# A decoder layer with product-key experts: 64 expert rows during the queries, head selections in pairs afterwards, two more row buffers

**Profiler page.** How to read it: one execution, slowest core, us unless ns; L and a number is a source line. 1 busy time by engine, 2 the same in 40 slices (tenths; PEclk the granted TensorE clock), 3 DMA queues, 4 the chain that set the end, 5 groups by cost and what they waited for, 6 DMA issues and landing times.

```text
span 3748.5 us, 30238 instructions
## 1 busy us (share of the span) xinstructions
PE 3282.9 (88%) x11390; PEld 2132.4 (57%) x11390; DVE 2441.7 (65%) x3688; ACT 368.1 (10%) x817; POOL 1341.7 (36%) x1003
## 2 busy tenths in 40 slices
PE   3798888899988789499999999999799998989980
PEld 3743333376654688356888888888444443434430
DVE  5537999935761349868998754444655655656669
ACT  0112222202221100201000000000000000000000
POOL 0004666601000013212228888887322323333333
PEclk9899989996559999799999999999899999999995
DMA  9632222248635778677999999999999999999995
GB/s 283 217 115 89 68 67 90 68 135 275 219 103 179 265 268 305 238 260 306 399 420 378 383 379 375 383 373 364 415 419 416 419 416 417 420 417 419 419 419 225
DMA packets 377937, 1108.41 MB, mean 296 GB/s; under 512 B 62865, under 2 KB 264129, under 8 KB 272449
## 3 DMA queue, kind: packets, MB, share of 16 engines
q0 software_dynamic: 119872, 574.80, 39.7%
q1 hardware_dynamic: 257920, 531.68, 39.1%
HBM read 1068.48 MB, written 37.93 MB: 295 GB/s over the span
## 4 chain that ended last, share of the span: by engine, by line
DMA 28%; POOL 13%; PE 12%; DVE 10%; issue 4%; ACT 0%; DVEq 0%; PEldq 0%; POOLq 0%
DMA resid<-in_expert_v,picks 13%; DMA region_b<-in_expert_v,picks 11%; POOL gmat L1415 9%; PE ps L1251 6%; PE ps L1278 5%; DMA region_b<-in_expert_u,picks 3%; POOL region_b L1408 3%; DVE region_b L1599 3%; DVE area L1616 2%; DMA wring<-in_w_qp 1%; POOL wring L1408 1%; DVE small L1476 1%; POOL resid L1408 1%; PE ps L1235 0%; DMA resid<-in_expert_u,picks 0%
## 5 line engine op out<-in xcount | busy, mean ns | idle before, releaser
L1300 PE MATMUL ps<-area,wring 128*128 128x256 f32 x4096 | 884.3, 380 | 0.6 <-ACT resid L1351 0.6
L1300 PEld LDWEIGHTS ps<-area,wring 128*128 128x128 f32 x4096 | 780.3, 191 | 104.4 <-ACT resid L1351 0.8
L1616 DVE SCALAR_TENSOR_TENSOR area<-region_b,small,area 128x2048 f32<-128x2048 f32 x167 | 392.4, 2351 | 263.3 <-DMA region_b<-in_expert_v,picks 259.6
L1599 DVE CUSTOM_DVE_ANT_0 region_b<-region_b,ps 128x2048 f32<-128x2048 f32 x171 | 386.8, 2286 | 230.5 <-DMA region_b<-in_expert_u,picks 229.5
L1408 POOL DMA_INDIRECT region_b<-in_expert_u,picks x211 | 239.6, 1136 | 830.5 <-DVE hidden L1599 444.8
L1312 PE MATMUL ps<-wring 128*128 128x512 f32 x1024 | 452.9, 605 | 58.7 <-DVE wring L1647 50.2
L1312 PE MATMUL ps<-wring,area 128*128 128x512 f32 x1024 | 446.1, 599 | 26.9 <-DVE area L1647 26.9
L1415 POOL DMA_INDIRECT gmat<-small,picks x256 | 403.5, 1576 | 78.1 <-issue 77.8
L1408 POOL DMA_INDIRECT region_b<-in_expert_v,picks x169 | 221.3, 1309 | 485.7 <-DVE area L1616 426.9
L1312 PEld LDWEIGHTS ps<-wring 128*128 128x128 f32 x1024 | 198.8, 195 | 312.4 <-issue 275.4
L1312 PEld LDWEIGHTS ps<-wring,area 128*128 128x128 f32 x1024 | 196.7, 193 | 276.1 <-issue 245.1
(11 more groups left out here) (278 smaller groups left out, 3428.5 us busy)
## 6 DMA issues: line engine op xcount, KB each, us to landing
wring<-in_expert_ut SPq DMA_DIRECT2D x128, 1024.0 KB, 8.6
wring<-in_expert_v SPq DMA_DIRECT2D x128, 1024.0 KB, 9.1
wring<-in_w_ada SPq DMA_DIRECT2D x48, 2048.0 KB, 9.4
wring<-in_w_in SPq DMA_DIRECT2D x16, 2048.0 KB, 9.2
wring<-in_w_out SPq DMA_DIRECT2D x16, 2048.0 KB, 9.2
wring<-in_w_qp SPq DMA_DIRECT2D x16, 2048.0 KB, 15.3
gmat<-zero POOLq DMA_DIRECT2D x16, 1024.0 KB, 16.2
resid<-in_x SPq DMA_DIRECT2D x8, 1024.0 KB, 12.3
```

The source lines that it names most:

```text
L1300: mm = pe.matmul(ps[:, 4 + a % 4, 0:DT], w[:, k, :], h2T_rest[:, k, P:3 * P], start=(k == 0), stop=(k == KD - 1))
L1599: dve.tensor_tensor_reduce(gather_buf[b], gather_buf[b], h2[t] if r < FROM_PSUM else h2_psum, 1.0, 0.0, ALU.mult, ALU.add, hiddens[t][:, s ...
L1616: ins = dve.scalar_tensor_tensor(a, gather_buf[b], coef[:, s:s + 1], a, ALU.mult, ALU.add)
```

**Timings so far.**

| | before |
|---|---|
| time, median of 3 runs | 3753.16 us (3751.63 to 3754.7) |
| the profiled execution's own time | 3750.67 us |
| its span | 3748.5 us |
| PE busy | 3282.9 us (88%) |
| VectorE busy | 2441.7 us (65%) |
| GpSimd busy | 1341.7 us (36%) |
| ScalarE busy | 368.1 us (10%) |
| bytes moved by DMA | 1108.41 MB, mean 296 GB/s |

**Task.**

```python
def _peer(h, w_qp, sub_keys, expert_u, expert_v):
    B, S, D = h.shape                      # 1, 512, 2048
    T = B * S
    t = h.reshape(T, D)
    q = (t @ w_qp).reshape(T, PEER_HEADS, 2, PEER_SUB_DIM)
    s = jnp.einsum('thic,ikc->thik', q, sub_keys,
                   preferred_element_type=jnp.float32)
    top_s, top_i = lax.top_k(s, PEER_TOPK)
    cand = top_s[:, :, 0, :, None] + top_s[:, :, 1, None, :]
    best_s, best = lax.top_k(cand.reshape(T, PEER_HEADS, PEER_TOPK * PEER_TOPK), PEER_TOPK)
    i0 = jnp.take_along_axis(top_i[:, :, 0], best // PEER_TOPK, axis=-1)
    i1 = jnp.take_along_axis(top_i[:, :, 1], best % PEER_TOPK, axis=-1)
    experts = i0 * PEER_N_KEYS + i1
    gates = jax.nn.softmax(best_s, axis=-1)
    ...
        u = expert_u[ec]
        v = expert_v[ec]
        act = jax.nn.gelu(jnp.einsum('td,thkd->thk', tc, u,
                                     preferred_element_type=jnp.float32), approximate=False)
        return jnp.einsum('thk,thkd->td', gc * act, v.astype(jnp.float32))
```

**Patch.** While the queries of tiles 1 to 3 run, VectorE takes 64 rows (40 to 103) and selects nothing. The 24 selections of tiles 1 to 3 then follow in four groups of six, (2,h), (3,h), (2,h+1), (3,h+1), (1,h), (1,h+1), with three rows behind each. Before, the eight selections of tile 1 came first, with five rows behind each, and those of tiles 2 and 3 after them. Two further buffers are used up to row 229, in places that later hold the dense gates: one from row 0, one from row 62. The former fifth and sixth are now opened at rows 106 and 186. The scatters begin at row 132 (before 121), the gates are first read back at row 262 (252), and piece q is weighted at row 272 + 14q (262 + 14q). The softmax of tile 1 gets its own storage, and ScalarE's exponentials stand at other places among its GELUs.

```diff
--- before.py
+++ after.py
@@ -1066,7 +1066,7 @@
 
         stream = [ring_a[0], ring_a[1], ring_b[0]]
         NSTREAM = len(stream)
-        gather_buf = [region_b[:, D * n:D * (n + 1)] for n in range(NB)] + [ring_b[1], resid[:, 3, :]]
+        gather_buf = [region_b[:, D * n:D * (n + 1)] for n in range(NB)] + [ring_b[1], resid[:, 3, :], kc[:, K_MASK:K_MASK + D], area[:, D:2 * D]]
         flat_piece = [ring_c[0], ring_c[1], area[:, 10240:12288], area[:, 14336:16384]]
         piece = [z.rearrange("p (a t) -> p a t", a=LEN) for z in flat_piece]
         gate_piece = [z.rearrange("p (a t) -> p a t", a=LEN) for z in (area[:, D:2 * D], kc[:, K_MASK:K_MASK + D])]
@@ -1092,10 +1092,11 @@
         X_AT = (3 * SLOTS, 4 * SLOTS + 1)
         ITEMS = 4 * SLOTS + 2
         STORE0 = 396
-        FIFTH, SIXTH = 90, 172
+        OPEN = {0: (0, ITEMS), 1: (0, ITEMS), 2: (0, ITEMS), 3: (0, ITEMS),
+                NB: (106, ITEMS), NB + 1: (186, ITEMS), NB + 2: (0, 230), NB + 3: (62, 230)}
         buffer, before, uses, held = [], [], [], {}
         for r in range(ITEMS):
-            free = [b for b in range(NB + (r >= FIFTH) + (r >= SIXTH)) if not (X_AT[0] < r < STORE0 + 8 and held.get(b) == X_AT[0])]
+            free = [b for b, (lo, hi) in OPEN.items() if lo <= r < hi and not (X_AT[0] < r < STORE0 + 8 and held.get(b) == X_AT[0])]
             b = min(free, key=lambda z: held.get(z, -1))
             buffer.append(b)
             before.append(held.get(b))
@@ -1104,13 +1105,18 @@
 
         FROM_PSUM = 40
         h2_psum = ps[:, 0:4, :].rearrange("p a b -> p (a b)")
-        SCATTER, SCATTERS = 121, 2 * SLOTS
-        GATE_LOAD = 252
-        MULT_AT = tuple(262 + 14 * q for q in range(PIECES))
+        SCATTER, SCATTERS = 132, 2 * SLOTS
+        GATE_LOAD = 262
+        MULT_AT = tuple(272 + 14 * q for q in range(PIECES))
+
+        held_last = [max(r for r in range(ITEMS) if buffer[r] == b) for b in (NB + 2, NB + 3)]
+        PAIRS = [[(2, h), (3, h), (2, h + 1), (3, h + 1), (1, h), (1, h + 1)] for h in range(0, PH, 2)]
+        SELECT = [(0, h) for h in range(PH)] + [z for pair in PAIRS for z in pair]
+        BEST = (0, 2, 0, 1)
 
         def picked_by(t, h):
 
-            return {0: 0, 1: 8, 2: 16, 3: 16}[t] + (h + 1 if t < 2 else 2 * h + t - 1)
+            return SELECT.index((t, h)) + 1
 
         with ExitStack() as six:
             def sem6(name):
@@ -1125,12 +1131,12 @@
             topi = sb6("topi", [P, 2 * PH, TOPK], U32)
             top = sb6("top", [P, 2 * PH, TOPK])
             topf = sb6("topf", [P, 2, TOPK])
-            bests = sb6("bests", [P, 2, PH, TOPK])
+            bests = sb6("bests", [P, 3, PH, TOPK])
             besti = sb6("besti", [P, PH, TOPK], U32)
             half_u = sb6("half_u", [P, 2, TOPK], U32)
             half_f = sb6("half_f", [P, 2, TOPK])
             side = sb6("side", [P, 2, TOPK])[:, :, :]
-            gsum = sb6("gsum", [P, 2, PH, 1])[:, :, :, :]
+            gsum = sb6("gsum", [P, 3, PH, 1])[:, :, :, :]
             hiddens = [sb6(f"hidden{n}", [P, SLOTS])[:, :] for n in range(2)]
 
             mix_ps = sem6("mix_in_psum")
@@ -1152,7 +1158,7 @@
             gate_e = sem6("gate_exp")
             gate_ok = sem6("dense_gates_ready")
             picked = sem6("head_experts_picked")
-            row_in = [sem6(f"row_in{b}") for b in range(NB + 2)]
+            row_in = [sem6(f"row_in{b}") for b in range(NB + 4)]
             row_used = sem6("row_used")
             hid_ok = sem6("hidden_ready")
             act_ok = sem6("gelu_ready")
@@ -1374,12 +1380,12 @@
                         if j == 0 and p >= KEEP:
                             act.wait_ge(piece_st[p % KEEP], 16 * (p // KEEP))
                         act.activation(piece[p % KEEP][:, j, :], ps[:, 4 + a % 4, 0:DT], ACT.Gelu).then_inc(s_ok, 1)
-                        if a == 2:
-                            gate_exponentials(1, slice(1, 2), slice(0, PH))
-                        if a in (20, 32, 44, 56):
-                            n = (20, 32, 44, 56).index(a)
-                            gate_exponentials(2 + n, slice(0, 2), slice(2 * n, 2 * n + 2))
-                        if a == 64:
+                        if a in (15, 29, 42, 56):
+                            n = (15, 29, 42, 56).index(a)
+                            gate_exponentials(1 + n, slice(0, 2), slice(2 * n, 2 * n + 2))
+                        if a == 62:
+                            gate_exponentials(5, slice(2, 3), slice(0, PH))
+                        if a == 68:
                             gelu(0)
                     gelu(1)
                     for n, t in enumerate((0, 1, 2, 3)):
@@ -1397,6 +1403,8 @@
                             pool.wait_ge(panel_used, first["end"] - 1)
                         elif b == NB + 1:
                             pool.wait_ge(picked, 4 * PH)
+                        elif b == NB + 3:
+                            pool.wait_ge(tr_ok, 4 * 3)
                         if r == X_AT[0] or r == X_AT[1]:
                             t = X_AT.index(r)
                             pool.wait_ge(x1_st, 16 * TT)
@@ -1435,6 +1443,7 @@
                             pool.wait_ge(tr_ok, 4 * 3)
                             for n in range(2):
                                 pool.wait_ge(scattered[n], 16 * SLOTS)
+                            pool.wait_ge(row_used, max(held_last) + 1)
                             load_gates(0)
                             load_gates(1)
                         for q, at in enumerate(MULT_AT[:-2]):
@@ -1535,7 +1544,7 @@
 
                     def largest_sums(t, h):
 
-                        best = bests[:, t % 2]
+                        best = bests[:, BEST[t]]
                         s = cand[:, 0].rearrange("p a b -> p (a b)")
                         v(dve.max(best[:, h, 0:8], s))
                         v(dve.max_index(besti[:, h, 0:8], best[:, h, 0:8], s))
@@ -1732,26 +1741,20 @@
                     assert done[0] == FROM_PSUM
                     dve.wait_ge(ev_ok, 4 * TT)
                     turn_to(0)
-                    for h in range(PH):
-                        choose_head(1, h)
-                        rows(5)
-                    gates_ask(slice(1, 2), slice(0, PH))
-                    for h in range(PH):
-                        choose_head(2, h)
-                        if h == 0:
-                            rows(5)
-                            gates_finish(1, slice(1, 2), slice(0, PH), 1)
-                        else:
-                            rows(2)
-                            if h % 2 == 1 and h > 1:
-                                gates_finish(h // 2 + 1, slice(0, 2), slice(h - 3, h - 1), 2)
+                    rows(64)
+                    for k, pair in enumerate(PAIRS):
+                        for n, (t, h) in enumerate(pair):
+                            choose_head(t, h)
                             rows(3)
-                        choose_head(3, h)
-                        rows(5)
-                        if h % 2:
-                            gates_ask(slice(0, 2), slice(h - 1, h + 1))
-                    rows(17)
-                    gates_finish(5, slice(0, 2), slice(6, 8), 2)
+                            if n == 3:
+                                gates_ask(slice(0, 2), slice(2 * k, 2 * k + 2))
+                            if n == 0 and k:
+                                gates_finish(k, slice(0, 2), slice(2 * k - 2, 2 * k), 2)
+                    gates_ask(slice(2, 3), slice(0, PH))
+                    rows(5)
+                    gates_finish(4, slice(0, 2), slice(6, 8), 2)
+                    rows(10)
+                    gates_finish(5, slice(2, 3), slice(0, PH), 1)
                     rows(X_AT[0] + 5 - done[0])
                     close_norm(0)
                     rows(ITEMS - done[0])
```

**Effect.** New time over old: 1.0065, so slower.

| | before | after |
|---|---|---|
| time, median | 3753.93 us | 3780.54 us |
| ratio to before, 95% interval | | 1.0065 (1.0053 to 1.0077) |
| span of the profiled execution | 3748.5 us | 3777.1 us |
| u stream on TensorE | 1769 to 2653 us | 1859 to 2743 us |
| first and last scatter starts | 1963 and 2608 us | 1974 and 2645 us |

A forecast was written before the change was run, and what follows sets the result against it. The DMA engines were taken as the bound, with room only in the query stage; about 18 rows of lead, worth 45 us of bytes at 418 GB/s, gave 3753 - 45 = 3708 us, between 3680 and 3742.

The forecast's parts named there:

- The rows of the query stage: Query stage, 1585 to 1766 us: without selections 3.4 us a row, about 52 rows by 1766 in place of 33.
- The query panels "taking their part": Query stage: the panels' part of the DMA traffic is allowed for in the estimated 3.4 us a row.
- the forecast mechanism: Query stage: more rows use the DMA room left at a share of 0.76 (286 GB/s), a lead of 19.
- The scatters: Scatter stretch: 5.0 us a row from row 132, near 1925 us, ending near 2580 where before near 2607.
- The selections, 5.2 us a row: After row 104, to about 2195 us: 24 selections with three rows each, 5.2 us a row against 4.0.
- the lead: Rows ahead of the kernel before: 19 by 1766 us, about 18 remaining when the scatters end near 2580.
- From there on everything is paced by bytes: After the scatters: 18 rows x 1.05 MB at 418 GB/s is 45 us.
- The rival that was named: Selections fall behind, ScalarE's exponentials hold GELUs and TensorE, second stream starts late: 3768 us; chance of slower 0.06.
- The two added buffers: Query stage: the two extra buffers only make the faster rows there possible.

**Why the prediction was wrong.**

The prediction was a gain of 45 us. The kernel became 27 us slower, 3780.54 us against 3753.93. The main cause is that GpSimd, which takes its work in a fixed order, stood still twice behind TensorE's progress, 60.7 us for a row buffer and 30.8 us for the first gates, and TensorE was late because the unbroken gathers crowded out its query panels. With both places moved, and the panels as late as ever, the kernel took 3728.0 us, 52 us less.

**The rows of the query stage: right, and more than forecast.** 19 rows more than before were expected by 1766 us at 3.4 us a row. It was 62 against 33, near 3 us a row. Part of this was taken from the query panels, as the next step shows.

**The query panels "taking their part": the step that failed.** The sum took TensorE's queries to end at 1766 us as before. But the gathers' queue and the panels' queue got the DMA engines by turns of one packet, as their counts say, 7851 packets of 8 KB beside 7872 of 1 KB between 1600 and 1780 us. With the gathers hardly pausing, their queue moved 64.29 MB and the panels' 8.06 MB in that time, a panel took 76.6 us from issue to landing in place of 15.4, and TensorE waited 88 us for its query weights in place of 9. The u stream, the dense pass over table u, started at 1859 us in place of 1769. Before, the selections between the rows had left pauses in which the panels came through. With the query panels cut to an eighth of their bytes (14.7 MB less, other queries and other experts) the u stream started at 1775.5 us. The kernel before was unchanged by this edit (3757.5 us, ratio 1.0003), and the changed kernel fell from 3780.5 to 3697.0 us, 60 us below the other. That holds two effects at once, panels on time and up to 35 us for 14.7 MB less in a stage whose DMA engines are full, so it is no measure of the lateness alone. It shows that the forecast mechanism, rows moved into unused DMA time, does bring a gain when nothing waits behind the panels.

**The scatters: near 1925 to 2580 us were forecast, 1974 to 2645 were measured.** This is the main cause of the outcome, one step behind the panels. Two scatters and a gather take GpSimd 5.25 us a row here (672 us for 128 rows), and this stretch has hardly any slack, so a late first scatter is a late last one. It was late by two fixed places in the programs, both tied to TensorE's progress. At row 106 GpSimd stood 60.7 us for a buffer in the ring of the query panels, until TensorE was at the last of them. And the first gates waited for an exponential that ScalarE's program has behind the sixteenth GELU of the u stream, which came at 1970 us. With both places moved, and the panels as late as ever, the first scatter started at 1894 us, the last at 2566, and the kernel took 3728.0 us, 52 us less. Either alone gave little: the buffer opened later alone, 3783.2 us, since the scatters then waited 78.7 us for the gates; the exponentials alone, 3771.1 us, since row 106 still came late and ScalarE then held up TensorE. The two waits stand one behind the other.

**The selections, 5.2 us a row: right in size, but what they leave of the lead was put too high.** They stretch the scatters: 672 us from first to last, where the kernel before took 645. The last scatter is 37 us later than before, and 26.6 of these are the stretch, 10.6 the later start. This did not decide the sign: the run with small panels had 671 us too, and was the fastest. But it limits the gain. The forecast kept 18 of the 19 rows of lead, 19 MB. With both waits cleared, the kernel that took 3728.0 us had moved 21.9 MB more than the kernel before at 1780 us, only 5.2 MB more at 2200, and 9.8 MB more at 2700, which is 23 us. So even then the gain was about 27 us and not 45. That the selections are what ate this lead is argued from the stretch in which it went; no run changed their order alone.

**"From there on everything is paced by bytes": right.** From 2700 us both kernels moved 418 GB/s. The changed kernel was then 11.8 MB behind the kernel before, where 19 MB ahead had been forecast, and 11.8 MB at that rate are 28 us, the 27 that were measured. The same holds in every other run: the bytes left to move at 2700 us, against those of the kernel before and at 418 GB/s, give the difference of the spans within 1.3 us.

**The rival that was named.** Exponentials queued on ScalarE were to hold the GELUs and with them TensorE, and pieces weighted later were to start the second stream late, for 3768 us. It had the sign right and came within 13 us of the time, but by luck, as it had the chain the wrong way round. In the changed kernel it is TensorE that is late, then the GELU, then the exponential, and VectorE and GpSimd wait. The second stream did start late, at 2744 us in place of 2681, but right behind the late u stream and not for want of pieces. The rival's chain did occur in the run where the exponentials alone were moved earlier: 18.7 us of waits on TensorE.

**The two added buffers.** They were forecast as what makes the fast rows possible. Without them the kernel took 3777.6 us, within 3 us of the changed kernel, and TensorE waited the same 74 us from 1585 us on; they did not do the harm, and the rows were nearly as fast without them (64.03 MB of gathers between 1600 and 1780 us, against 64.29).

Left open: whether panels in larger packets, or a cap on the gathers while panels are due, gain anything over the 3728 us with both waits cleared. That was not tried. The 83 us between the changed kernel with full and with small panels are no measure of it, as up to 35 us of them (14.7 MB at 418 GB/s) are the missing bytes. The run with small panels is 31 us faster than the one with both waits cleared, and those bytes account for that: the late panels seem to have cost little beyond the two waits behind them.

**What to carry to other kernels.**

Unused DMA bandwidth in a stage is not free for the taking if a second queue there carries what the busiest engine waits for: compare the two queues' packets, not only their bytes, and ask what a panel's time to landing becomes when the other queue never pauses. When work is moved within fixed programs, list every place that is tied to the progress of another engine (a buffer in its ring, an exponential behind its n-th result) and move these places together; one alone only shifts the wait to the next. A ledger of bytes by stretch, GB/s times length, told the outcome of all seven kernels here, the changed one and the six variants, within 1.3 us. It says where a kernel that ends DMA-bound gained or lost its time, and the waits in those stretches say why.

**What the runs showed of the hardware.**

Two queues in use at once moved 8821 and 7920 packets in 180 us, but 64 and 8 MB; of the large packets of one and the small ones of the other there were 7851 and 7872. The count of gathers in flight mattered little to that split: with four buffers in place of six the panels' queue moved 9.3 MB in place of 8.1, and TensorE's wait for the panels was 74.4 us against 74.2. And 14.7 MB fewer bytes in a stage with a DMA share of 0.76 gave nothing (ratio 1.0003).
